# A transformer block with 32 experts: weights laid out in reading order, and in groups 1 to 6 one 4 MB transfer for two units

## The edit

The host lays out x in columns, the input, output and expert weights in the order in which they are read, so that each load is one run per partition. TensorE's transposes of x are gone. A unit is now half of a 512-row slice (gate, up) or half of the rows for 512 output columns (down) of all four experts, in 16 KB runs. In groups 1 to 6 two units are one transfer of 4 MB into two adjacent places, issued when both are used. The buffers are declared in an order that makes `attention`, `ring` and `ln_gb` adjacent. The bias products go ahead of the k and v products. Idle products stand in the router stage. The down product goes by output columns, and the tail is rearranged: only 512 columns are held in PSUM, and gain and shift rows are kept in SBUF.

```diff
             for q in range(4):
-                sp.dma_start(x_raw[:, :, 512 * q:512 * q + 512],
-                             x_v[:, :, 512 * q:512 * q + 512]).then_inc(x_in[q], 16)
...
+                sp.dma_start(xt_arena[:, 1024 * q:1024 * q + 1024],
+                             x_cols[:, 1024 * q:1024 * q + 1024]).then_inc(x_in[q], 16)
...
-                    sp.dma_start(ring[:, slot, :].rearrange("p (k c) -> p k c", c=P),
-                                 w_in_v[:, :, col:col + P * PAIRS][:, :, ds(P * s, P)]).then_inc(chunk_in[slot], 16)
+                    src = w_in[col // P:col // P + PAIRS, :, :][ds(s, 1), :, :]
+                    sp.dma_start(ring[:, slot, :], src.rearrange("o p n -> p (o n)")).then_inc(chunk_in[slot], 16)
...
-            for g in range(8):
-                act.wait_ge(xt_mm, g + 1)
-                copy(x_hi[:, 2 * g:2 * g + 2, :].rearrange("p k t -> p (k t)"), bank[g][:, :]).then_inc(x_hi_ready, 1)
+            for q in range(4):
+                act.wait_ge(x_in[q], 16)
+                copy(x_hi[:, 4 * q:4 * q + 4, :], x_cols_f32[:, 4 * q:4 * q + 4, :]).then_inc(x_hi_ready, 1)
...
+            def load_paired_group(group):
+
+                for g in range(0, UNITS, 2):
+                    sp.wait_ge(duo_used, UNITS * group + (g + 2 - PLACES))
+                    d = g // 2
+                    rows, n = ((w_gate, w_up)[d % 2], d // 2) if g < GATE_UP else (w_down, d - GATE_UP // 2)
+                    sp.dma_start(both_places(g), rows[ds(group, 1), n, :, :].rearrange("o p n -> p (o n)")).then_inc(
+                        later_place(0, g)[1], 16)
+
+            with sp.Fori(1, QUADS - 1) as group:
+                load_paired_group(group)
...
+            def idle_product(columns):
+                mm(bank[4][:, 0:columns], ident, cst[:, 0:columns], start=True, stop=True)
+
+            for _ in range(5):
+                idle_product(512)
...
+                    for h in range(2):
+                        w = duo(2 * d + h)
+                        for kk in range(2 * h, 2 * h + 2):
...
+                        last.then_inc(duo_used, 1)
...
+                down(1)
+                back(0)
+                if final:
+                    pe.wait_ge(rows_kept, 8)
+                    for a in range(TA):
+                        hold(a)
+                down(2)
+                back(1)
+                down(3)
+                back(2)
+                if final:
+                    for a in range(TA):
+                        pe.wait_ge(slots_act, 3 * i + 3)
+                        mm(bank[2 + a][:, :], gated_t[:, a, :], y_slots[:, 1536:2048],
                            start=False, stop=True, skip_group_check=True).then_inc(held, 1)
```

More of the change, by code:

```diff
@@ L338, in wait_chunk, with row_kept_at @@
                 eng.wait_ge(out_dve, BIAS_DVE.index(n) + 1)
-        shift_kept_at = z_arena[:, 0, :]
+        def row_kept_at(which, c):
+            return z_arena[:, which, 512 * c:512 * c + 512]
         UNITS = 24
-        SOLO, SOLO_END = 1, QUADS - 1
         GATE_UP = 16
@@ L373, in later_place, with paired_place, both_places @@
             n = (g - len(EXTRAS)) % PLACES
-            fills_before = FIRST_PLACES.count(n) - 3
+            fills_before = FIRST_PLACES.count(n) - 3 - (0 if g % 2 == 0 else 3 * (QUADS - 2))
             return places[n], duo_in[n], 48 * group + 16 * (fills_before + g // PLACES + 1)
+        def paired_place(group, g):
+            _, arrived, signals = later_place(group, g)
+            place = both_places(g - g % 2)[:, 2 * CHUNK * (g % 2):2 * CHUNK * (g % 2) + 2 * CHUNK]
+            return place.rearrange("p (u n) -> p u n", u=2), arrived, signals if g % 2 == 0 else None
+        def both_places(g):
+            n = (g - len(EXTRAS)) % PLACES
+            start = RING0 - 2 * CHUNK if n == PLACES - 1 else RING0 + 2 * CHUNK * n
+            return store[:, start:start + 4 * CHUNK]
         def fullest(eng):
@@ L428, in load_duo, with half_of_eleventh @@
                 d, v = divmod(g, 2)
[L429 to L437, removed]
+                rows, n = ((w_gate, w_up)[d % 2], d // 2) if g < GATE_UP else (w_down, d - GATE_UP // 2)
+                src = rows[ds(group, 1), n, :, 2 * v * CHUNK:2 * (v + 1) * CHUNK]
                 sp.dma_start(to.rearrange("p u n -> p (u n)"), src.rearrange("o p n -> p (o n)")).then_inc(done, 16)
-            def half_of_eleventh(u, to, done):
-                sp.dma_start(to, w_up_v[0, 1, :, u, 2 * CHUNK:3 * CHUNK]).then_inc(done, 16)
+            def half_of_eleventh(h, to, done):
+                sp.dma_start(to, w_up[0, 2, :, (2 + h) * CHUNK:(3 + h) * CHUNK]).then_inc(done, 16)
             def early_duo(g):
@@ L484, in _, with load_group @@
                     early_duo(g)
[L486 to L499, removed]
+            def load_group(group, before):
+                for g in range(UNITS):
                     sp.wait_ge(duo_used, UNITS * group + before + (g - PLACES + 1))
                     place, arrived, _ = later_place(0, g)
-                    load(group, g, place, arrived)
-            with sp.Fori(SOLO, SOLO_END) as group:
-                load_group(group, 0, load_solo)
+                    load_duo(group, g, place, arrived)
+            def load_paired_group(group):
+                for g in range(0, UNITS, 2):
+                    sp.wait_ge(duo_used, UNITS * group + (g + 2 - PLACES))
+                    d = g // 2
+                    rows, n = ((w_gate, w_up)[d % 2], d // 2) if g < GATE_UP else (w_down, d - GATE_UP // 2)
+                    sp.dma_start(both_places(g), rows[ds(group, 1), n, :, :].rearrange("o p n -> p (o n)")).then_inc(
+                        later_place(0, g)[1], 16)
+            with sp.Fori(1, QUADS - 1) as group:
+                load_paired_group(group)
             sp.wait_ge(y_init, 4 * 2 * TA)
@@ L508, in _ @@
                 sp.dma_start(rows[0:97:32, :], src[0].rearrange("(c n) -> c n", c=4)).then_inc(rows_in, 16)
[L509 to L514, removed]
+            load_group(QUADS - 1, 0)
             def more(r):
                 with sp.Fori(0, QUADS) as group:
-                    load_group(group, r * (UNITS * QUADS), load_duo)
+                    load_group(group, r * (UNITS * QUADS))
             overflow_rounds(sp, most, more)
@@ L611, in _ @@
             kvb_high_parts(0)
+            kvb_high_parts(1)
+            act.dma_start(sinks_sb, sinks[0].partition_broadcast(P)).then_inc(small_in, 16)
+            act.dma_start(small[:, 16:32], gains).then_inc(small_in, 16)
+            high_parts(0, 0, 0)
             for b in (4, 5):
@@ L776, in quad_of_experts @@
                 copy(hid_t[:, :, :].rearrange("p j s -> p (j s)"), bank[0][:, :]).then_inc(hidt_ready, 1)
-                for c in range(4 if last else 0):
-                    act.wait_ge(shift_spread, c + 1)
-                    copy(shift_kept_at[:, 512 * c:512 * c + 512], bank[2 + c % 2][:, :]).then_inc(shift_kept, 1)
                 for c in (0, 2, 3):
[L781 to L784, removed]
+                    act.wait_ge(duo_used, UNITS * i + (GATE_UP + 2 * c + 2))
                     copy(y_slots[:, 512 * c:512 * c + 512], bank[4 + c][:, :]).then_inc(slots_act, 1)
+                    for n in range(8 if last and c == 0 else 0):
+                        act.wait_ge(rows_spread, n + 1)
+                        copy(row_kept_at(n // 4, n % 4), bank[2 + n % 2][:, :]).then_inc(rows_kept, 1)
             def experts(base, first, end):
@@ L813, in link, with bias_columns @@
                 dve.wait_ge(semaphore, steps[0])
-            for g in range(8):
-                dve.wait_ge(x_hi_ready, g + 1)
-                dve.tensor_tensor(x_lo[:, 2 * g:2 * g + 2, :].rearrange("p k t -> p (k t)"), bank[g][:, :],
-                                  x_hi[:, 2 * g:2 * g + 2, :].rearrange("p k t -> p (k t)"),
-                                  ALU.subtract).then_inc(x_lo_ready, 1)
-            for b in range(4):
+            dve.wait_ge(oh_in, 16)
+            dve.tensor_copy(oh_bf[:, :], oh_f32[0:96, :]).then_inc(rel_ready, 1)
+            for q in range(4):
+                dve.wait_ge(x_hi_ready, q + 1)
+                dve.tensor_tensor(x_lo[:, 4 * q:4 * q + 4, :], x_cols_f32[:, 4 * q:4 * q + 4, :],
+                                  x_hi[:, 4 * q:4 * q + 4, :], ALU.subtract).then_inc(x_lo_ready, 1)
+            def bias_columns(b):
                 dve.wait_ge(bias_mm, b + 1)
@@ L825, in _ @@
             for h in range(2):
+                for b in (2 * h, 2 * h + 1):
+                    bias_columns(b)
                 dve.wait_ge(kvb_hi_ready, h + 1)
@@ L1127, in quad_of_experts @@
                         dve.wait_ge(back_mm, 8 * i + n + 1)
-                        dve.tensor_tensor(part, part, bank[4 + n % 2 if final else n % 4][:, :],
+                        dve.tensor_tensor(part, part, bank[n % 2 if final else n % 4][:, :],
                                           ALU.add).then_inc(y_added, 1)
```

(205 more changed lines are left out.)

138 lines of the change are left out of this document (43 added, 95 removed).

## The computation

```python
proj = einsum('bsd,dc->bsc', h, w_in)          # 256 tokens, 2048 wide
o_a  = stick_breaking_attention(q_a, k_a, v_a) # 16 heads of 64
o_b  = sliding_window_sink_attention(q_b, k_b, v_b, rel_bias, sinks)
h = layernorm(ALPHA * h + concat(rmsnorm(o_a), rmsnorm(o_b)) @ w_out)
gates = top 2 of the 8 experts in the best of 4 groups, for each token
hid = silu(einsum('td,edf->tef', h, w_gate)) * einsum('td,edf->tef', h, w_up)
y   = einsum('tef,efd->td', hid * gates, w_down)   # 32 experts, 2048 x 512 each
h = layernorm(ALPHA * h + y)
```

## The kernel as it stood

| what | value |
|---|---|
| median of 3 runs | 1290.84 us (1290.28 to 1293.91) |
| profiled execution, its own time | 1291.37 us |
| its span | 1289.4 us |
| PE / DVE / ACT busy | 75% / 29% / 22% |
| DMA share in the chain that ended last | 49% (PE 45%) |
| bytes moved | 463.00 MB, mean 359 GB/s |
| packets | 113688, of which 72928 under 2 KB |

### Its profile

How to read it: one execution, slowest core, us unless ns; L and a number is a source line. 1 busy time by engine, 2 the same in 40 slices (tenths; PEclk the granted TensorE clock), 3 DMA queues, 4 the chain that set the end, 5 groups by cost and what they waited for, 6 DMA issues and landing times.

```text
span 1289.4 us, 15811 instructions
## 1 busy us (share of the span) xinstructions
PE 962.3 (75%) x6501; PEld 577.7 (45%) x6501; DVE 379.1 (29%) x670; ACT 288.3 (22%) x481; POOL 51.8 (4%) x60
## 2 busy tenths in 40 slices
PE   7999999999979676468449645865685396458575
PEld 6999999978844142124114311521341143114221
DVE  5667677686342130021003000300300030003005
ACT  4776676773131010001001000100100010001012
POOL 1012111110000000000000000000000000000002
PEclk8999999999989797688779777986886797779778
DMA  9965558486679999999999999999999999999995
GB/s 285 231 159 131 131 131 262 163 346 218 253 322 421 425 426 428 427 429 427 429 429 426 429 429 426 429 430 427 428 430 427 428 429 427 428 429 426 428 418 191
DMA packets 113688, 463.00 MB, mean 359 GB/s; under 512 B 5088, under 2 KB 72928, under 8 KB 85488
## 3 DMA queue, kind: packets, MB, share of 16 engines
q1 hardware_dynamic: 112800, 462.33, 90.1%
q10 hardware_dynamic: 848, 0.09, 0.1%
HBM read 460.31 MB, written 2.10 MB: 359 GB/s over the span
## 4 chain that ended last, share of the span: by engine, by line
DMA 49%; PE 45%; SPq 2%; DVE 1%; issue 1%; ACT 1%; ACTq 0%; POOL 0%; DVEq 0%
DMA ring<-in_w_exp_up 31%; DMA ring<-in_w_exp_down 17%; PE bank L1500 10%; PE bank L1245 5%; PE bank L1246 5%; PE bank L1247 5%; PE bank L1512 4%; PE bank L1275 2%; PE bank L1486 2%; PE bank L1277 2%; PE bank L1276 2%; SPq L438 2%; PE bank L1458 1%; PE bank L1317 1%; PE bank L1588 1%
## 5 line engine op out<-in xcount | busy, mean ns | idle before, releaser
L1500 PE MATMUL bank<-ring,ot_arena 128*32 128x512 f32 x1344 | 245.3, 721 | 159.3 <-DMA ring<-in_w_exp_up 111.8
L1500 PEld LDWEIGHTS bank<-ring,ot_arena 128*32 128x32 f32 x1344 | 65.5, 129 | 323.9 <-issue 282.1
L1512 PE MATMUL bank<-ring,xt_arena 128*32 128x512 f32 x576 | 108.7, 727 | 111.3 <-DMA ring<-in_w_exp_down 111.3
L1245 PE MATMUL bank<-hx_r,ring_r 128*128 128x256 f32 x512 | 148.5, 290 | 0.0
L1246 PE MATMUL bank<-ln_gb_r,ring_r 128*128 128x256 f32 x512 | 144.7, 283 | 0.0
L1247 PE MATMUL bank<-hx_r,ring_r 128*128 128x256 f32 x512 | 144.7, 283 | 0.0
L1458 PEld LDWEIGHTS bank<-kv_arena,hx 128*128 128x128 f32 x512 | 114.1, 311 | 18.2 <-issue 17.3
L1458 PE MATMUL bank<-kv_arena,hx 128*128 128x128 f32 x512 | 116.9, 385 | 1.2 <-DVE kv_arena L1057 1.2
L1500 PE MATMUL bank<-ln_gb,ot_arena 128*32 128x512 f32 x224 | 115.0, 673 | 0.0
L1500 PE MATMUL bank<-attention,ot_arena 128*32 128x512 f32 x224 | 115.0, 673 | 0.0
L1512 PEld LDWEIGHTS bank<-ring,xt_arena 128*32 128x32 f32 x576 | 28.1, 131 | 187.6 <-issue 138.4
(11 more groups left out here) (249 smaller groups left out, 1308.6 us busy)
## 6 DMA issues: line engine op xcount, KB each, us to landing
ring<-in_w_exp_up SPq DMA_DIRECT2D x60, 2048.0 KB, 21.8
ring<-in_w_exp_down SPq DMA_DIRECT2D x46, 2048.0 KB, 20.6
ring<-in_w_exp_gate SPq DMA_DIRECT2D x34, 2048.0 KB, 15.8
ring<-in_w_in SPq DMA_DIRECT2D x32, 1024.0 KB, 10.2
ln_gb<-in_w_exp_gate SPq DMA_DIRECT2D x15, 2048.0 KB, 18.8
attention<-in_w_exp_gate SPq DMA_DIRECT2D x15, 2048.0 KB, 23.2
ring<-in_w_out SPq DMA_DIRECT2D x16, 1024.0 KB, 5.1
ln_gb<-in_w_exp_down SPq DMA_DIRECT2D x8, 2048.0 KB, 19.3
```

The source lines that it names most:

```text
L1245: mm(to[:, 0:T], hi[:, k, :], x_hi[:, k, :], start=(k == 0), stop=False)
L1500: last = mm(to, xg[:, k, cols], w[u][:, DE * kk:DE * kk + DE], start=(k == 0), stop=(k == KD - 1))
L1512: last = mm(to, hid_t[:, 2 * n + jj, cols], w[u][:, at:at + 512], start=(n == 0 and jj == 0), stop=(n == 1 and jj == 1))
```

## On the chip

The kernel now needs 0.58% less time.

| | before | after |
|---|---|---|
| median | 1292.92 us (13 runs) | 1286.10 us (13 runs) |
| ratio to before, 95% interval | | 0.9942, 0.9935 to 0.9950 |
| span of the profiled execution | 1289.4 us | 1284.3 us |
| DMA packets | 113688 | 28777 |

The change made the kernel 0.58% faster, 7.5 us by the ratio and 5.1 us between the two profiled executions. The forecast was 18.5 us and 1272 us; 1286.10 us lies above its range of 1262 to 1282.

The account below looks back on a forecast made before the run. The DMA stream of expert weights was taken to bound the kernel from about 400 to 1265 us. Terms 7 + 1 + 3.5 + 2 + 5 = 18.5 us off 1290.8 gave 1272 us, 8 times in 10 within 1262 to 1282.

Parts of the forecast that it names:

- What bounds it: From about 400 to 1265 us the expert weights' DMA stream bounds; TensorE savings ahead start it earlier, one for one.
- The stream, 5.5 us: Expert weight stream: 3.5 us off from 32 KB runs in groups 1 to 6, 2 us for group 0 and last group.
- Earlier release and idle products, 1 us: Ahead of the stream: earlier release of the first half unit and the idle products give 1 us.
- The front, 7 us: Kernel start: loads take some 10 us, last k and v product ends near 26 us instead of 33.3; 7 us off.
- The tail, 5 us off: From last landing to first statistics: 9.8 us of products shrink to about 5 us, taking 5 us off.
- The rival that I had named: Weight stream: 32 KB packets or pair releases leave gaps, rate falls 3%, 21 us, ending at 1297 us; slower given 0.03.

## Review

### Why the prediction was wrong

The main cause of the gain that was measured, 0.58%, is the length of a packet in the weight stream. The kernel is bound by that stream for some 890 us, with the DMA engines full. With 32 KB runs per partition they move 431 GB/s, with 16 KB runs 428. Put back to 2 MB transfers in 16 KB runs the kernel took 1291.6 us instead of 1286.1 (0.9980 of the time before instead of 0.9942), and with the 4 MB transfers kept but cut into 16 KB packets it took 1291.8 us (0.9984); with 2 MB transfers in 32 KB runs it took 1285.6 us (0.9934). The run's length carries 0.38% of the gain, and not the size or the number of the transfers. The rest is what an earlier start of the stream left over after a longer tail.

Point by point, of the 18.5 us forecast:

- *What bounds it.* That a saving ahead of the stream moves its start one for one, and that the releases by pairs leave no gaps, was right: the 1.9 us gained by 33 us were still there at 355 us, and the rate rose. A pair's 16 products take 3.5 us, not the 2 us that I gave them (64 entries of two pairs in 7.00 us), which is still far below the 9.8 us of 4 MB.
- *The stream, 5.5 us.* Measured 5.4 us from the first refill to the last landing. The sum held, its parts did not: for the longer runs of groups 1 to 6 I had counted 3.5 us, half of the 7 us that the cost of a packet gave, because the engines were full already; with 16 KB runs put back in them the stream took 4.5 to 4.8 us longer. For group 0 and the last group I had counted 2 us, and 0.6 to 0.9 us are left. That the two misses cancel is luck. (The rate that follows from the two measured ones is 432 GB/s, not the 433 that I wrote; 431 was measured.)
- *Earlier release and idle products, 1 us.* Measured 2.2 us. The half units gave 1.8 us. The other 0.4 us came in the router stage, where the idle products stand: the stretch from 360 to 380 us went from a granted clock of 0.74 to 1.00, and from the choice of the experts (369.44 us before, 367.55 after) to the first gathering product it took 1.5 us instead of 1.9; the sixteen gathering products behind it took 3.74 us instead of 3.81. No run took the idle products out, so this share is read from the traces alone.
- *The front, 7 us.* This step failed: it gave 1.9 us, and the last k and v product ended at 31.41 us where I had 26. I had taken 4.4 MB at the full 428 GB/s from 3 us on, some 10 us. But the windows of 3 to 10 us moved 311 GB/s on the mean, and the first half of the k and v weights landed at 14.5 us and the second at 17.0, where before the change ScalarE had begun to copy the first at 14.21 us. What the removed transposes freed was spent waiting for that landing: TensorE stood idle for 7.45 us ahead of it. From the copy on, the path took 16.9 us: 64 bias products put between the k and v products cost 1.6 us of it, and the first sixteen k and v products took 0.21 us each, the later ones 0.12. Before the change the same products took 0.21 us at a granted clock of 0.50 (19.8 to 23.7 us) and 0.12 at 1.00, so by their times these ran at 1.2 GHz; the profile of after has no record of the clock ahead of 19.8 us.
- *The tail, 5 us off.* This step failed with the wrong sign: from the last landing to the end it took 4.4 us longer, 24.35 us instead of 19.93, 1.6 us of it ahead of ScalarE's first product of the last LayerNorm and 2.8 behind. The 9.8 us were counted from 1264.5 us, the landing that the chain of waits named. Behind it the second halves of the last slice were landing until 1269.5 us, under products that did not need them; the old tail had hidden 5.0 us of the stream. The new tail needs the whole last unit first. From the true last landing to the first statistics of the part held in PSUM it took 3.9 us before and 6.4 after, since a finished part's products, additions and statistics now stand in between. With those products put ahead of the last down product, the kernel took 1283.6 us (0.9926, against 0.9942; the intervals overlap) and the last down product was followed by these statistics after 1.8 us instead of 4.4.
- *The last LayerNorm, not in the sum at all.* The gain rows had moved from PSUM to SBUF. The three of VectorE's eight multiplications that started while GpSimd added bias rows, also from SBUF, then took 1.75 us instead of 0.68, the other five still 0.68 or 0.69, and GpSimd's additions took 1.7 us instead of 1.26; from ScalarE's first product to the end it took 15.9 us instead of 13.1. With the gain rows in PSUM again the multiplications took 0.68 us and the kernel 1282.3 us (0.9910). The Trainium skill (SBUF — State Buffer, section "SBUF: two separate sides") says that a VectorE instruction with two SBUF inputs and a GpSimd instruction that reads SBUF take one pair of ports in turns, each for its whole length. The trace agrees: a multiplication of VectorE took 1.75 us and an addition 1.63 us beside GpSimd, 0.68 and 0.69 us without it.

So -4.1 and -5.4 us of start and stream stand against +4.4 us of tail, -5.1 us in all, which is the difference of the two spans.

The rival that I had named, gaps in the stream and 3% less rate, did not come about. The two costs that did come stood in the diff, in the lines on the tail and on the rows kept in SBUF.

Open: the two repairs of the tail were not run together, and no front with the bias products placed elsewhere or other orders of loading was tried.

### What to carry to other kernels

Where the DMA engines are full, the run per partition still counts above 8 KB: a packet of twice the length took 10 to 13 ns less than two, and the rate went from 420 to 428 to 431 GB/s for 8, 16 and 32 KB; look for it in the rate of the stretch, since the share of the engines is 1.00 either way. When a tail is rearranged, ask up to which time the old one had bytes landing behind its work: the landing that a chain of waits names is the last one waited for, not the last. And where VectorE and GpSimd work side by side and GpSimd reads SBUF, leave VectorE one operand in PSUM.

### What the runs showed of the hardware

Transfers of 64 neighbouring partitions, 0 to 63 and then 64 to 127, moved 211 GB/s with all DMA engines busy, and the kernel took 2020 us; the same bytes by even and odd partitions moved 431 GB/s and took 1285.6 us. Splitting each transfer by halves of the partitions cost half of the rate here, and the share of busy engines did not show it. The two splits also read the weights in another order (2 MB in one piece, or every second 32 KB run), and no run tells that apart from the partitions they write.

The Trainium skill (SBUF — State Buffer, section "Door 1: The DMA port swizzle") puts partitions 0 to 63 on eight of sixteen ports and 64 to 127 on the other eight. Both runs agree with it. No run here looked at the ports themselves.
